# Values of all heads in a phase of their own, through DRAM, in a two-layer decoder trunk

## Chip, core and metric

One of the eight cores of a Trainium2 chip runs the kernel. The metric is the device time of one execution in microseconds (us); before, the median of three runs is 1124.01, from 1123.23 to 1124.56.

## The reference

A sequence of 1024 tokens of width 1024 in float32 goes through a gated short convolution layer and then an attention layer. Only the second is touched. It has 16 heads of 64:

```python
h = _rmsnorm(x, norm_g)
proj = jnp.einsum('bsd,de->bse', h, w_in)      # q | k | v | z | forget
q = _rmsnorm(to_heads(q), q_g); k = _rmsnorm(to_heads(k), k_g); v = to_heads(v)
c = jnp.cumsum(log_sigmoid(f_logit), axis=-1)
s = einsum(q, k) * scale + c[..., :, None] - c[..., None, :]
p = softmax(where(kpos <= qpos, s, neg)); o = einsum(p, v)
x + einsum('bse,ed->bsd', o * silu(z), w_out)
```

## The kernel before

Five engines run instruction lists written by hand; each runs its own in order and waits on counting semaphores. Every float32 operand of a matmul is kept as a rounded part and a rest (hi and lo), and a product is three matmuls: hi by hi, hi by lo, lo by hi. The first layer fills the first 425 us and is not touched.

**The attention layer** works on pairs of heads. *Iteration* `it` (0 to 8) has eight *steps* `i`. It projects pair `it` and, beside it, runs attention for pair `it - 1`; iteration 0 only projects, iteration 8 has no projection and does a part of the output layer ahead in its place (`out_ahead`). The normalised x, transposed, stays on chip as `h_hi` and `h_lo`, with tokens along the columns.

*Projection.* A *unit* is one of q, k, z, v of the pair for one half (512) of the tokens: eight *pieces* `piece` of three matmuls of 128x512, into one of two PSUM banks (`B_PROJ`). Eight units make 64 pieces, eight in each step. VectorE evacuates each unit and multiplies by the token's 1/rms `inv` (`qk_evac`, `vz_evac`). For q and k, ScalarE squares the half (`square`), GpSimd makes the rest of the square, TensorE sums it over a head (`head_square`, two matmuls), ScalarE guesses the inverse root by Ln and Exp (`guess`) and VectorE refines it and scales the half in four operations (`refine`). In between the second and third of these it does the mask and maximum of the *next* step's first softmax (the argument `between`). Then ScalarE (`stack_q_hi`, `stack_k_hi`), VectorE (`stack_q_lo`) and GpSimd (`stack_k_lo`) copy the halves of a head, *side* 0 or 1, into the stacks q1, q2, k1, k2. v comes out of its unit with head columns on partitions, so TensorE transposes it for each side (`transpose_v`, eight transposes of 64x128), and `v_split` and `v_low` write its hi and lo parts to `v_st`.

*Attention.* Steps 0 to 3 are side 0, 4 to 7 side 1. Step `i` treats 2 x 128 query rows against the keys up to them, with t = 3, 2, 1, 0 (`STEPS`): 896 and 1024 keys, 640 and 768, 384 and 512, 128 and 256. For each of the two row blocks: `scores` (TensorE), mask and `row_max` (VectorE), `softmax_exp` (ScalarE), the reciprocal of the sum `invert` (VectorE), `normalise` (GpSimd). With t of 2 or 3 both row blocks use the same two banks, so the second scores wait for the first exponential. One step later the t + 1 *chunks* of the block follow: `transpose_p` on TensorE, `pt_split` (a cast) on ScalarE, `pt_low` (its rest) on VectorE, `pv` (the product with the values) on TensorE. `out_copy`, `out_sum` and `out_gate` put the halves together and multiply by SiLU of z, which `z_silu` makes on ScalarE with a table load before and after it. `split_w` (ScalarE) and `w_low` (GpSimd) make hi and lo of each weight tile; SP issues its load.

The order on TensorE is that of `iteration` from line 851: scores, two pieces, two chunks' transposes, two pieces, the head square, the second scores, then chunk by chunk `pv`, a transpose and a piece. The other engines' `iteration` functions (1241, 1773, 1998, SP's 488) set theirs.

## Time and profile before

| | |
|---|---|
| median of three runs | 1124.01 us |
| profiled execution | 1123.64 us, span 1121.8 |
| busy: TensorE, VectorE, ScalarE, GpSimd | 1101.5, 767.0, 600.9, 576.4 us |
| granted TensorE clock | 1.00 |
| chain that ended last | TensorE 90%, VectorE 4%, ScalarE 2% |
| DMA | 64.53 MB, 58 GB/s over the span |

The span runs from the first to the last instruction. TensorE's busy time counts each matmul from its start to its modelled end, and these overlap; what a matmul costs is read from the distance of two starts. Iteration 0 runs from 431 us to the first scores at 478.3, iterations 1 to 7 follow in 73.8 us each, iteration 8 starts at 994.9.

### The profile page before, as it was taken

How to read it: one execution, taken by the hardware profiler on the slowest of the kernel's cores; microseconds unless marked ns; L12 is line 12 of the kernel's file. 1: busy time of each engine (PE TensorE's matmuls, PEld its weight loads, DVE VectorE, ACT ScalarE, POOL GpSimd, SP SyncE). 2: the span in 40 equal slices, each digit the busy share in tenths (PEclk: the TensorE clock that was granted, in tenths of full speed). 3: DMA queues.
4: the chain of work that ended last, by engine and by line, in shares of the span. 5: the costliest groups of instructions: out<-in, count | busy, mean ns of one | idle time of the engine just before them, and what ended most of it. 6: DMA issues, size and time to landing. Idle time of an engine off the chain costs nothing.

```text
span 1121.8 us, 15527 instructions
## 1 busy us (share of the span) xinstructions
PE 1101.5 (98%) x5562; PEld 918.6 (82%) x5562; DVE 767.0 (68%) x1176; ACT 600.9 (54%) x1014; POOL 576.4 (51%) x396
## 2 busy tenths in 40 slices
PE   6999999999999999999999999999999999989998
PEld 4788888888888887788888888888888888877887
DVE  6997787667766325757777777687677777886641
ACT  5553232323343424676766766757667677676510
POOL 4235665555553646355555555645555545555420
PEclk9999999999999999999999999999999999999999
DMA  6202202120235412110100110101001101012142
GB/s 226 76 0 75 76 1 76 75 75 1 76 108 176 124 45 80 45 53 24 39 21 20 39 39 20 39 21 39 20 20 39 39 20 38 21 38 77 57 169 75
DMA packets 20284, 64.53 MB, mean 58 GB/s; under 512 B 2928, under 2 KB 3056, under 8 KB 20208
## 3 DMA queue, kind: packets, MB, share of 16 engines
q1 hardware_dynamic: 20064, 63.53, 16.9%
q8 instruction: 45, 0.74, 0.3%
q14 instruction: 31, 0.25, 0.1%
q10 hardware_dynamic: 144, 0.00, 0.0%
HBM read 54.88 MB, written 8.65 MB: 57 GB/s over the span
## 4 chain that ended last, share of the span: by engine, by line
PE 90%; DVE 4%; ACT 2%; DMA 1%; issue 1%; POOL 0%; SPq 0%; ACTq 0%; DVEq 0%; POOLq 0%
PE ps L578 37%; PE ps L602 26%; PE ps L685 6%; PE ps L776 6%; PE ps L737 6%; PE ps L757 5%; PE ps L799 1%; PE ps L792 1%; PE ps L709 1%; PE ps L793 1%; DVE b_lo L1407 1%; DMA raw<-in_w_cout 1%; DVE b_lo L1534 1%; PE ps L596 1%; DVE h_lo L1833 1%
## 5 line engine op out<-in xcount | busy, mean ns | idle before, releaser
L578 PE MATMUL ps<-h_hi,w_hi 128*128 128x512 f32 x632 | 262.6, 416 | 0.6 <-DVE h_lo L1833 0.4
L578 PE MATMUL ps<-h_hi,w_lo 128*128 128x512 f32 x632 | 248.2, 393 | 0.0
L578 PE MATMUL ps<-h_lo,w_hi 128*128 128x512 f32 x632 | 248.0, 392 | 0.0
L1896 POOL TENSOR_TENSOR a_lo<-raw,a_hi 128x512 fp32r<-128x512 f32 x94 | 138.3, 1482 | 146.7 <-ACT a_hi L974 146.7
L602 PE MATMUL ps<-b_hi,a_hi 128*128 128x512 f32 x456 | 179.2, 393 | 3.2 <-DVE b_lo L1407 3.1
L602 PE MATMUL ps<-b_hi,a_lo 128*128 128x512 f32 x456 | 177.7, 390 | 0.0
L602 PE MATMUL ps<-b_lo,a_hi 128*128 128x512 f32 x456 | 177.7, 390 | 0.0
L578 PEld LDWEIGHTS ps<-h_hi,w_lo 128*128 128x128 f32 x632 | 118.7, 188 | 26.9
L1978 POOL TENSOR_TENSOR p_small<-p_small,rdenom 128x640 f32<-128x640 f32 (+1 forms) x64 | 71.7, 1120 | 131.0 <-DVE rdenom L1693 130.8
L578 PEld LDWEIGHTS ps<-h_hi,w_hi 128*128 128x128 f32 x632 | 119.3, 189 | 17.2 <-DVE h_lo L1833 1.4
L578 PEld LDWEIGHTS ps<-h_lo,w_hi 128*128 128x128 f32 x632 | 119.6, 189 | 14.6 <-issue 0.2
L1965 POOL TENSOR_TENSOR w_lo<-w_raw,w_hi 128x1024 fp32r<-128x1024 f32 x39 | 94.6, 2425 | 63.0 <-ACT w_hi L946 63.0
L974 ACT ACTIVATE a_hi<-raw 128x512 fp32r<-128x512 f32 x94 | 58.0, 628 | 119.1 <-DMA raw<-in_w_cin 44.4
L1699 DVE TENSOR_TENSOR pt_lo<-ps,pt_hi 128x512 fp32r<-128x512 f32 (+1 forms) x160 | 96.8, 630 | 34.8 <-ACT pt_hi L1200 33.1
L1978 POOL TENSOR_TENSOR p_big<-p_big,rdenom 128x896 f32<-128x896 f32 (+1 forms) x64 | 77.2, 1206 | 54.7 <-DVE rdenom L1693 54.7
L602 PEld LDWEIGHTS ps<-b_hi,a_hi 128*128 128x128 f32 x456 | 85.6, 188 | 23.5 <-DVE b_lo L1407 4.8
L602 PEld LDWEIGHTS ps<-b_lo,a_hi 128*128 128x128 f32 x456 | 85.6, 188 | 18.1 <-issue 0.5
L602 PEld LDWEIGHTS ps<-b_hi,a_lo 128*128 128x128 f32 x456 | 85.6, 188 | 17.9
L1685 DVE TENSOR_REDUCE neg_max<-ps 128x1 f32<-128x896 f32 (+7 forms) x128 | 97.0, 758 | 4.4
L1200 ACT ACTIVATE pt_hi<-ps 128x512 fp32r<-128x512 f32 (+1 forms) x160 | 83.0, 551 | 23.4 <-PE ps L757 21.6
L737 PE MATMUL ps<-k,q 128*128 128x512 f32 (+5 forms) x384 | 90.5, 344 | 2.9 <-ACT p_big L1190 2.9
L737 PEld LDWEIGHTS ps<-k,q 128*128 128x128 f32 x384 | 68.4, 188 | 17.6 <-ACT p_big L1190 5.6
(185 smaller groups left out, 2066.4 us busy)
## 6 DMA issues: line engine op xcount, KB each, us to landing
w_raw<-in_w_ain SPq DMA_DIRECT2D x32, 512.0 KB, 3.5
raw<-in_w_cin SPq DMA_DIRECT2D x28, 512.0 KB, 4.4
xy<-in_x SPq DMA_DIRECT2D x16, 512.0 KB, 4.7
raw<-in_w_cout SPq DMA_DIRECT2D x8, 512.0 KB, 4.5
x_dram<-xy SPq DMA_DIRECT2D x8, 512.0 KB, 4.1
w_raw<-in_w_aout SPq DMA_DIRECT2D x8, 512.0 KB, 4.0
out<-y SPq DMA_DIRECT2D x7, 512.0 KB, 6.9
raw<-in_w_cin SPq DMA_DIRECT2D x8, 256.0 KB, 8.6
```

The costliest lines, as they stand in the source:

```text
L578: last = mm(ps[:, bank, :], st[slot][:, k, :], mov(k)[:, halves(h)], start=(at == 0 and (when or k == 0) and st is w_hi and mov is mov_hi) ...
L602: ins = mm(ps[:, bank, :], st[:, i % RING, k, :], mov[:, k, :], start=(first and st is a_hi and mov is b_hi[b]), stop=(last and st is a_lo ...
L685: ins = mm(ps[:, BANKS[u % 8], :], st[:, i, k % KH, :], mov[Y_SLOT + s][:, 2 * c + h, :], start=(first and k == ks[0] and st is a_hi and m ...
L737: last = mm(ps[:, bank, 0:w], a[:, side, qs:qs + P], b[:, side, c * w:(c + 1) * w], start=(a is q1), stop=(a is q2))
L776: last = mm(ps[:, B_OUT, at + skip:at + 2 * P], v_st[:, side, 2 * c + kp, :], mov[:, g % 2, kp * 2 * P:(kp + 1) * 2 * P - skip], start=(c ...
L974: A(a_hi[:, i % RING, :, :], entry_source(i), ACT.Copy).then_inc(s_ahi, 1)
L1200: A(pt_hi[:, g % 2, 0:w], ps[:, B_PT + g % 2, 0:w], ACT.Copy).then_inc(s_pth, 1)
L1685: v.tensor_reduce(neg_max[:, col:col + 1], src, ax, ALU.max, negate=True).then_inc(s_max, 1)
L1699: TT(pt_lo[:, g % 2, 0:w], ps[:, B_PT + g % 2, 0:w], pt_hi[:, g % 2, 0:w].bitcast(F32), ALU.subtract).then_inc(s_ptl, 1)
L1896: TT(a_lo[:, i % RING, :, :], entry_source(i), a_hi[:, i % RING, :, :].bitcast(F32), ALU.subtract).then_inc(s_alo, 1)
L1965: TT(w_lo[slot][:, :, :], w_raw[:, slot, :, :], w_hi[slot][:, :, :].bitcast(F32), ALU.subtract).then_inc(s_wlo, 1)
L1978: TT(p, p, rdenom[:, col:col + 1].broadcast_to([P, w]), ALU.mult).then_inc(s_pn, 1)
```

## The change

The values leave the projection. After iteration 0, TensorE runs a phase `values` of its own: for two groups of eight heads (512 value columns), for all eight blocks of 128 tokens, `h` is the stationary operand and a slice of the value weights (128x512) the moving one, so the result has tokens on partitions and needs no transpose. All eight PSUM banks accumulate at once; for the first six slices the order is slice by slice, for the last two bank by bank. ScalarE and GpSimd split the slices (`v_slice_high`, `v_slice_low`, three buffers); ScalarE and VectorE empty the banks, multiplying by `inv_col`, a copy of 1/rms with tokens on partitions that goes through DRAM (`v_high`, `v_low`, three buffers `v_out`); ScalarE issues their stores to `v_dram`, in runs of 512 bytes (`v_store`). SP later loads one head's values into `v_st`, 512 KB, per side (`load_v`).

An iteration then has six units, 48 pieces: `PLAN` gives the steps 8, 5, 6, 5, 8, 5, 6, 5 of them. Weight splits are in steps 0, 3, 5; the evacuations of the q and k halves in steps 1, 3, 4, 5 (before 1 to 4), their guesses and refinements in 2, 4, 5, 6 (before 2 to 5). `stack_q_hi` of side 0 moves from early in step 6 to the end of step 4, `stack_k_hi` of side 1 from step 1 to 2, `z_silu` from the end of step 7 to the end of the next iteration's step 1. PSUM bank 7, which took the transposed values too, is left to the head squares.

```diff
+PLAN = ((2, 1, 1, 1, 1, 1, 1), (2, 1, 0, 0, 1, 1, 0), (2, 1, 1, 1, 1, 0, 0), (2, 1, 0, 1, 1, 0, 0))
+UNITS = 6
+UNIT_READ = {1: 0, 3: 1, 4: 2, 5: 3}
+UNIT_NORMED = {2: 0, 4: 1, 5: 2, 6: 3}
+SPLIT_AT = {0: 1, 3: 2, 5: 3}
...
+V_RING = 3
+V_BANKS = (2, 3, 0, 1, 4, 5, 6, 7)
+V_BANKS_K = (2, 3, 4, 5, 6, 7, 0, 1)
...
+                tiles = w_ain[16 * g + 3:16 * g + 16:4]
+                sp.dma_start(vw_raw[:, j % 2, :, :], tiles[:, :, k, :].rearrange("r p c -> p r c"))\
+                    .then_inc(s_vraw[j % 2], 16)
...
+                sp.dma_start(v_st[:, side, :, :].bitcast(F32), v_dram[2 * pair + side]).then_inc(s_vl[side], 16)
...
-                    pe.wait_ge(s_vlo, 2 * pair + side + 1)
+                    pe.wait_ge(s_vl[side], 16 * (pair + 1))
...
+                    if g == 1 and k == 0:
+                        pe.wait_ge(s_vlo, V_BANKS.index(t) + 1)
+                    pe.wait_ge(s_vsl, j + 1)
+                    tokens = slice(t * P, (t + 1) * P)
+                    for st, mov in ((hh, vw_hi), (hh, vw_lo), (hl, vw_hi)):
+                        ins = mm(ps[:, t, :], st(k)[:, tokens], mov[:, j % V_RING, :],
+                                 start=(k == 0 and st is hh and mov is vw_hi), stop=(k == KT - 1 and st is hl))
+                    return ins
+                for g in range(V_GROUPS):
+                    for k in range(KT - 2):
+                        for t in V_BANKS_K:
+                            last = block_product(g, k, t)
+                        last.then_inc(s_vus, 1)
+                    for t in V_BANKS[:-1]:
+                        block_product(g, KT - 2, t)
+                        block_product(g, KT - 1, t).then_inc(s_vd, 1)
+                    block_product(g, KT - 2, V_BANKS[-1]).then_inc(s_vus, 1)
+                    last = block_product(g, KT - 1, V_BANKS[-1])
+                    last.then_inc(s_vd, 1)
...
+                if proj:
+                    plan = PLAN[i % 4]
+                    first = first_piece(i) + sum(plan[:at])
+                    for f in range(first, first + plan[at]):
+                        piece(it, f)
...
+            def v_slice_high(j):
+                act.wait_ge(s_vraw[j % 2], 16 * (j // 2 + 1))
+                if counted(j - V_RING + 1):
+                    act.wait_ge(s_vus, j - V_RING + 1)
+                A(vw_hi[:, j % V_RING, :], vw_raw[:, j % 2, :, :].rearrange("p r c -> p (r c)"), ACT.Copy)\
+                    .then_inc(s_vsh, 1)
+            def v_high(n):
+                t = V_BANKS[n % KT]
+                act.wait_ge(s_vd, n + 1)
+                act.wait_ge(s_icol, 16)
+                if counted(n - V_RING + 1):
+                    act.wait_ge(s_vst[n % V_RING], 16 * (n // V_RING))
+                A(v_out[:, n % V_RING, :, 0:DH], ps[:, t, :].rearrange("p (h d) -> p h d", d=DH), ACT.Copy,
+                  scale=inv_col[:, t:t + 1]).then_inc(s_vhi, 1)
+            def v_store(n):
+                g, t = n // KT, V_BANKS[n % KT]
+                act.wait_ge(s_vlo, n + 1)
+                act.dma_start(v_dram[KT * g:KT * (g + 1), :, t, :].rearrange("h p c -> p h c"),
+                              v_out[:, n % V_RING, :, :].bitcast(F32)).then_inc(s_vst[n % V_RING], 16)
+            def values():
+                for g in range(V_GROUPS):
+                    for j in range(V_RING, KT + 1) if g == 0 else range(KT + 1, V_SLICES):
+                        v_slice_high(j)
+                    for n in range(KT * g, KT * (g + 1)):
+                        v_high(n)
+                        if n > KT * g:
+                            v_store(n - 1)
+                    v_store(KT * (g + 1) - 1)
...
-                    if proj and i % 2 == 0:
-                        n = N_AIN + 4 * it + i // 2 + 1
-                        split_w(n, (N_AIN + i // 2 + 1) % 2, 2 * it + (N_AIN + i // 2 + 1) // 2)
+                    if proj and i in SPLIT_AT:
+                        n = N_AIN + 3 * it + SPLIT_AT[i]
+                        split_w(n, n % 2, n // 2)
...
-                        v_split(it - 1, 0)
                         stack_q_hi(it - 1, 1)
...
-                    if att and i == 1:
-                        v_split(it - 1, 1)
-                        if proj:
-                            stack_k_hi(it - 1, 1)
-                    if not proj and i == 2:
+                    if att and i == 2:
                         stack_k_hi(it - 1, 1)
-                    if proj and 2 <= i <= 5:
-                        guess(it, i - 2)
+                    if proj and i in UNIT_NORMED:
+                        guess(it, UNIT_NORMED[i])
...
-                    if proj and i == (6 if att else 5):
-                        stack_q_hi(it, 0)
+                    if not att and i == 5:
+                        v_slice_high(0)
+                        v_slice_high(1)
+                    if not att and i == 7:
+                        v_slice_high(2)
...
-                    if proj and 1 <= i <= 4:
-                        square(it, i - 1)
-                    if proj and i == 7 and not last:
-                        z_silu(it)
-                    if not proj and i == 1:
+                    if proj and i in UNIT_READ:
+                        square(it, UNIT_READ[i])
+                    if att and i == 1:
                         z_silu(it - 1)
...
+                    if proj and i == 4:
+                        stack_q_hi(it, 0)
...
+            def v_low(n):
+                t = V_BANKS[n % KT]
+                dve.wait_ge(s_vhi, n + 1)
+                STT(v_out[:, n % V_RING, :, DH:P], ps[:, t, :].rearrange("p (h d) -> p h d", d=DH),
+                    inv_col[:, t:t + 1], v_out[:, n % V_RING, :, 0:DH].bitcast(F32), ALU.mult, ALU.subtract)\
+                    .then_inc(s_vlo, 1)
...
-                        vz_evac(it - 1, 7)
-                    if proj and 1 <= i <= 4:
-                        qk_evac(it, i - 1)
+                    if att and proj and i == 0 and it > 1:
+                        z_evac(it - 1, 1)
+                    if proj and i in UNIT_READ:
+                        qk_evac(it, UNIT_READ[i])
...
-                    if proj and 5 <= i:
-                        vz_evac(it, i - 1)
-                    if att and i == 0:
-                        v_low(it - 1, 0)
+                    if proj and i == 7:
+                        z_evac(it, 0)
...
-                    if proj and 2 <= i <= 5:
-                        local = refine(it, i - 2, base, local, i + 1 if att else None)
+                    if proj and i in UNIT_NORMED:
+                        local = refine(it, UNIT_NORMED[i], base, local, i + 1 if att else None)
...
+            z_evac(0, 1)
+            for n in range(2 * KT):
+                v_low(n)
...
+                TT(vw_lo[:, j % V_RING, :], vw_raw[:, j % 2, :, :].rearrange("p r c -> p (r c)"),
+                   vw_hi[:, j % V_RING, :].bitcast(F32), ALU.subtract).then_inc(s_vsl, 1)
```

**Where the orders move.** ScalarE from step 4 to the first cast of step 5, before (w_hi is the weight split, p the exponential, pt_hi the cast, y0 the guess, sq the square, osum `out_copy`):

```order
L1190 ACTIVATE p_big,denom<-ps,neg_max 128x896
L1200 ACTIVATE pt_hi<-ps 128x384
L1305 ACTIVATE y0<-ps,eps_col 128x512
L1307 ACTIVATE y0<-y0 128x512
L1190 ACTIVATE p_big,denom<-ps,neg_max 128x1024
L1316 ACTIVATE sq_raw<-kn 128x512
L1318 ACTIVATE sq_hi<-sq_raw 128x512
L1210 ACTIVATE osum<-ps 64x512
L1190 ACTIVATE p_small,denom<-ps,neg_max 128x640
L1200 ACTIVATE pt_hi<-ps 128x512 x2
```

and with the change:

```order
L1426 ACTIVATE y0<-ps,eps_col 128x512
L1428 ACTIVATE y0<-y0 128x512
L1286 ACTIVATE p_big,denom<-ps,neg_max 128x1024
L1435 ACTIVATE sq_raw<-kn 128x512
L1437 ACTIVATE sq_hi<-sq_raw 128x512
L1315 ACTIVATE q1<-qn 64x1024
L1316 ACTIVATE q2<-qn 64x1024
L1306 ACTIVATE osum<-ps 64x512
L1042 ACTIVATE w_hi1<-w_raw 128x1024
L1286 ACTIVATE p_small,denom<-ps,neg_max 128x640
L1296 ACTIVATE pt_hi<-ps 128x512 x2
```

Two copies to the q stack now stand behind the square and ahead of `out_copy`, a weight split and the exponential of step 5 (640 columns).

VectorE at the same place with the change (newton to qn is `refine` of the second q half, mask and maximum between are those of step 5, L1878 an evacuation):

```order
L1814 RECIPROCAL rdenom<-denom 128x1
L1857 TENSOR_TENSOR newton<-y0 128x512
L1859 SCALAR_TENSOR_TENSOR ps<-ps,newton 128x512
L1800 TENSOR_TENSOR ps<-ps,mask_bf 128x128
L1806 TENSOR_REDUCE neg_max<-ps 128x1
L1863 SCALAR_TENSOR_TENSOR ps<-ps,y0 128x512
L1865 SCALAR_TENSOR_TENSOR qn<-qn,gq,ps 128x512
L1827 TENSOR_TENSOR osum<-ps,osum 64x512
L1878 TENSOR_TENSOR kn<-ps,inv 128x512
```

The last of the four, which writes qn, is what the q copies wait for; in the old order the same half is refined in step 3 and copied in step 6.

ScalarE from step 6 to step 7, before:

```order
L1190 ACTIVATE p_big,denom<-ps,neg_max 128x384
L1200 ACTIVATE pt_hi<-ps 128x512 x2
L1219 ACTIVATE q1<-qn 64x1024
L1220 ACTIVATE q2<-qn 64x1024
L1200 ACTIVATE pt_hi<-ps 128x384
L1190 ACTIVATE p_big,denom<-ps,neg_max 128x512
L1229 ACTIVATE k1<-kn 64x1024
L1230 ACTIVATE k1<-kn 64x1024
L1210 ACTIVATE osum<-ps 64x512
L1190 ACTIVATE p_small,denom<-ps,neg_max 128x128
L1200 ACTIVATE pt_hi<-ps 128x512
```

and with the change:

```order
L1296 ACTIVATE pt_hi<-ps 128x512 x2
L1426 ACTIVATE y0<-ps,eps_col 128x512
L1428 ACTIVATE y0<-y0 128x512
L1296 ACTIVATE pt_hi<-ps 128x384
L1286 ACTIVATE p_big,denom<-ps,neg_max 128x512
L1325 ACTIVATE k1<-kn 64x1024
L1326 ACTIVATE k1<-kn 64x1024
L1306 ACTIVATE osum<-ps 64x512
L1286 ACTIVATE p_small,denom<-ps,neg_max 128x128
L1296 ACTIVATE pt_hi<-ps 128x512
```

Before, the copies to k1 follow in step 6 a refinement of step 5. With the change the guess for that refinement stands a few rows ahead of them, and between guess and copies VectorE refines, with the maximum of step 7 (128 columns) in the middle.

## Rows read from the trace of the kernel before

**Rows 1.** Stretches: iteration 0, one pair, iteration 8, part of it; us, busy (count) by engine, clock, DMA.

```profile
431.40:478.26 46.86, 46.22 (x202) 37.66 (x201) 32.77 (x36) 29.78 (x36) 22.27 (x13) 1.00 0.23 70
699.66:773.46 73.80, 73.80 (x418) 63.15 (x417) 54.50 (x104) 51.82 (x90) 40.42 (x29) 1.00 0.09 30
994.87:1068.67 73.80, 68.26 (x385) 57.12 (x384) 48.97 (x91) 42.40 (x79) 36.59 (x26) 1.00 0.21 65
1000.00:1012.00 12.00, 8.62 (x54) 6.74 (x54) 8.15 (x13) 9.00 (x14) 10.37 (x6) 1.00 0.15 45
```

**Rows 2.** Timeline of TensorE in iteration 0: start, length, line, tiles, [idle before].

```profile
433.00 0.39 PE L578 MATMUL ps<-h_hi,w_lo 128*128 128x512 f32 x1
...
444.36 0.39 PE L578 MATMUL ps<-h_lo,w_hi 128*128 128x512 f32 x1
```

**Rows 3.** Timeline of TensorE, transposes of the values of one side.

```profile
703.35 0.40 PE L578 MATMUL ps<-h_hi,w_lo 128*128 128x512 f32 x1
703.68 0.71 PE L799 MATMUL ps<-ident,v_t 64*128 64x64 f32 x8
704.32 1.20 PE L737 MATMUL ps<-k,q 128*128 128x512 f32 x4
```

**Rows 4.** Timeline of VectorE in one pair.

```profile
747.15 0.29 DVE L1679 TENSOR_TENSOR ps<-ps,mask_bf 128x128 f32<-128x128 f32 x1
747.47 0.82 DVE L1685 TENSOR_REDUCE neg_max<-ps 128x1 f32<-128x640 f32 x1
748.22 0.69 DVE L1742 SCALAR_TENSOR_TENSOR ps<-ps,y 128x512 f32<-128x512 f32 x1
748.94 0.75 DVE L1744 SCALAR_TENSOR_TENSOR kn<-kn,gk,ps 128x512 f32<-128x512 f32 x1
749.60 0.68 DVE L1706 TENSOR_TENSOR osum<-ps,osum 64x512 f32<-64x512 f32 x1
...
750.27 1.26 DVE L1699 TENSOR_TENSOR pt_lo<-ps,pt_hi 128x512 fp32r<-128x512 f32 x2
...
771.96 1.22 DVE L1720 TENSOR_TENSOR q<-qn,q 64x1024 fp32r<-64x1024 f32 x1
```

**Rows 5.** Timeline of ScalarE in one pair.

```profile
746.92 0.59 ACT L1210 ACTIVATE osum<-ps 64x512 f32<-64x512 f32 x1
748.33 0.80 ACT L1190 ACTIVATE p_small<-ps,neg_max 128x640 f32<-128x640 f32 x1 [0.82 <-DVE neg_max L1685]
749.02 0.19 ACT L1190 ACTIVATION_READ_ACCUMULATOR p_small<-ps,neg_max 128x1 f32 x1
749.12 1.07 ACT L1200 ACTIVATE pt_hi<-ps 128x512 fp32r<-128x512 f32 x2
...
750.81 0.69 ACT L1305 ACTIVATE y<-ps,eps_col 128x512 f32<-128x512 f32 x1 [0.61 <-PE ps L793]
751.53 0.63 ACT L1307 ACTIVATE y<-y 128x512 f32<-128x512 f32 x1
...
760.11 1.05 ACT L1219 ACTIVATE q<-qn 64x1024 fp32r<-64x1024 f32 x1
761.06 1.05 ACT L1220 ACTIVATE q<-qn 64x1024 fp32r<-64x1024 f32 x1
```

**Rows 6.** Timeline of ScalarE, SiLU of z and the next weight split.

```profile
772.93 1.06 ACT L1323 ACTIVATE y<-y 128x1024 f32<-128x1024 f32 x1
774.01 1.28 ACT L1324 ACT_TABLE_LOAD   x1
775.30 1.06 ACT L946 ACTIVATE w_hi<-w_raw 128x1024 fp32r<-128x1024 f32 x1
```

**Rows 7.** Waits of TensorE in iteration 8: us in total, times, longest.

```profile
PE ps L737 <- ACT p_big L1190: 2.7, 3, 1.5
```

**Rows 8.** Landing of transfers: of x_dram's tile; of the inputs' loads (page, last figure).

```profile
DMA to landing us min/median/max: 2.6/3.6/7.0
```

```profile
xy<-in_x SPq DMA_DIRECT2D x16, 512.0 KB, 4.7
```

**Rows 9.** Costliest groups (page): busy us, mean ns of one, idle before.

```profile
L1896 POOL TENSOR_TENSOR a_lo<-raw,a_hi 128x512 fp32r<-128x512 f32 x94 | 138.3, 1482 | 146.7 <-ACT a_hi L974 146.7
...
L974 ACT ACTIVATE a_hi<-raw 128x512 fp32r<-128x512 f32 x94 | 58.0, 628 | 119.1 <-DMA raw<-in_w_cin 44.4
```

More of the change, by code:

```diff
@@ L62, with first_piece, v_stores @@
 CHUNKS = 20
+PLAN = ((2, 1, 1, 1, 1, 1, 1), (2, 1, 0, 0, 1, 1, 0), (2, 1, 1, 1, 1, 0, 0), (2, 1, 0, 1, 1, 0, 0))
[3 more added lines that the diff above has]
+SPLIT_AT = {0: 1, 3: 2, 5: 3}
+V_GROUPS = 2
+V_SLICES = V_GROUPS * KT
+V_RING = 3
+V_BANKS = (2, 3, 0, 1, 4, 5, 6, 7)
+V_BANKS_K = (2, 3, 4, 5, 6, 7, 0, 1)
+def first_piece(i):
+    return sum(sum(PLAN[j % 4]) for j in range(i))
+def v_stores(n, i):
+    return (n - i + V_RING - 1) // V_RING
 def keys(t, par):
@@ L292, in hybrid @@
         s_qkraw = sem("qk_evacuated")
-        s_vz = sem("vz_evacuated")
+        s_z = sem("z_evacuated")
+        s_icol = sem("inv_column_landed")
+        s_irow = sem("inv_stored")
+        s_vraw = [sem(f"v_weights_landed{i}") for i in range(2)]
+        s_vsh = sem("v_weights_hi_made")
+        s_vsl = sem("v_weights_lo_made")
+        s_vus = sem("v_slices_used")
+        s_vd = sem("v_units_done")
+        s_vhi = sem("v_hi_made")
+        s_vlo = sem("v_lo_made")
+        s_vst = [sem(f"v_stored{i}") for i in range(V_RING)]
+        s_vl = [sem(f"v_landed{i}") for i in range(2)]
         s_qsq = sem("qk_squared")
@@ L514, in iteration @@
                         c_rows(0, it)
+                        for j in range(3, V_SLICES):
+                            load_slice(j)
+                            if j == 12:
+                                load_v(0, 0)
+                                load_v(0, 1)
+                else:
+                    load_v(pair, 1)
             iteration(0, True, False)
@@ L1343, in _ @@
             iteration(0, True, False, False)
+            values()
             iteration(1, True, True, False)
@@ L1828, in iteration @@
                         add_ahead(0)
+                    if not proj and i == 3:
+                        add_ahead(2)
                 return local
@@ L2029, in _ @@
             iteration(0, True, False)
+            for j in range(V_RING, V_SLICES):
+                v_slice_low(j)
             iteration(1, True, True)
```

232 lines of the change are left out of this document (120 added, 112 removed).

## Prediction

> **What bounds the kernel now.** I read the busy time by stretch first. In the middle of the attention iterations a head pair takes 73.80 us and TensorE is busy for all of it, at a granted clock of 1.00; VectorE has 54.5 us of work in it, ScalarE 51.8, GpSimd 40.4 [rows 1]. So TensorE sets the pace there, and what it does per pair can be priced by its own spacing. One matmul of 128x512 takes 0.227 us of the engine: fifty of them stand between the starts at 433.00 and at 444.36 [rows 2]. The eight small transposes of the values delay the next score matmul from 703.58 (one spacing after the start at 703.35) to 704.32, 0.74 us [rows 3]. The last iteration, with no new projection, is the second thing to see: it gives TensorE 56 pieces of work in place of 64 and no head squares, 7.3 us less, and yet the same 73.80 us pass, with TensorE busy for 68.26 of them [rows 1] and held by exponentials [rows 7]. The slack under the projection is thus small: other engines' chains show as soon as the cover gets thinner.
>
> **The change, part by part.** The profiled execution took 1123.64 us (0.37 under the median of 1124.01); the sum is made on it.
>
> *The values' matmuls* are 48 per pair before and 384 in the new phase, the same number in the same three-product form. The phase costs 384 x 0.227 = 87.2 us of TensorE [rows 2]; no score or softmax runs beside it.
>
> *Iteration 0* has no attention and loses 48 x 0.227 = 10.9 of its 46.86 us [rows 1]. Not all of it: on VectorE the second q half is now evacuated behind the four normalising operations of the first (some 0.7 each [rows 4]), and on ScalarE two slices of value weights (0.63 each by the form in [rows 9]) stand ahead of the last square. I give back 1.5 and take -9.4; ends -11 and -6.
>
> *Feeding the phase.* A slice of 128x512 needs 0.63 on ScalarE and 1.48 on GpSimd [rows 9] and a load, and lasts TensorE 24 x 0.227 = 5.4 us: hidden. The forget gate's stores and the slices stand in one SP queue, but the third slice and later are wanted over 10 us into the phase; hidden too.
>
> *Emptying the phase.* Each of the 16 blocks needs 0.63 on ScalarE, 0.7 on VectorE and a store, with three output buffers, while TensorE ends one every 6 x 0.227 = 1.4 us in each group's last stretch. Three buffers turn in about 2 + store; a 512 KB transfer of the first layer's result to or from DRAM lands in 2.6 to 7.0 us, median 3.6 [rows 8]. These stores are cut into runs of 512 bytes, which no row of that size is; loads in runs of 2 KB took 4.7 [rows 8], though several were queued. I take 4.0, nearer the median. Then the last block of a group is empty about 5.2 us behind TensorE. The second group loses 2.8 in all: its first blocks wait for emptied banks, and its second slice is split on ScalarE only after them. And the first softmax (mask and maximum 1.4, exponential 1.1 at 896 columns, a little over the 1.07 and 0.95 of 640 in [rows 4, 5]) begins when VectorE has done the last block, so the second scores of pair 0 wait 5.2 + 2.5 less the 3.5 of scores and pieces ahead of them, 4.2. Together 7.0; with stores of 2.6 it is 2, with 7.0 it is 18. The Trainium skill ("DMA: Bandwidth & Descriptors", Specifications) puts the smallest run at full rate at 512 bytes. By that rule the store would be as quick as the 3.6 row and the sum 5.0 instead of 7.0; no run here shows it yet.
>
> *The seven full iterations* each lose 48 matmuls (10.9) and two batches of transposes (1.5): 73.8 - 12.4 = 61.4 us if TensorE stays dense. VectorE keeps 54.5 less four operations of 0.68 = 51.8. That would be 84% of the time, by an engine that works in its written order and waits in it. So I followed one pair through the new orders, with the rows' durations and 0.04 us from an end to the next start (748.29 to 748.33 [rows 4, 5]). It waits at these places:
>
> - Step 4 into 5, **5.1 us**. ScalarE now copies the q stack at the end of step 4, so it waits there for the second q half to be normalised; VectorE does that with the maximum for step 5 in the middle of it. After the scores of step 5: 0.75 until VectorE reaches the mask (a reciprocal and two operations follow the exponential that also let the scores start), mask and maximum 1.07, the last two operations 1.47 [rows 4], the two copies 2.0, the copy of the output 0.6 [rows 5], a weight split 1.06 [rows 6], the exponential 0.95 [rows 5], lags 0.05: 7.9. TensorE meanwhile has three pieces (9 x 0.227), eight transposes (some 1.0) and a head square (2 x 0.227), 3.5. It waits 4.4, and 0.7 more later in the step, since the chunks' casts start late.
> - Step 6 into 7, **4.0 us**: the same with the k stack. 0.7 until the mask, mask and maximum of 128 columns 0.55, two operations 1.45, copies 2.05, output 0.6, exponential 0.5, then the first cast 0.6 and its rest 0.7 [rows 4, 5]: 7.1 against 3.1 of cover.
> - Step 2, **2.3 us**: the gate's SiLU with its two table loads, 3.6 [rows 6], stands ahead of the exponential, and the k copies (2.0) and a guess (1.3, [rows 5]) ahead of the third cast.
> - Step 3, **1.9 us**: VectorE got that step's last reciprocal late, and then has four normalising operations, a sum of outputs and an evacuation ahead of the first rest of a cast (0.7 each).
> - The next pair's first scores, **1.5 us**: they wait for VectorE's rest of the q stack (1.22 [rows 4]), now the last thing it does.
> - Step 6, 0.4.
>
> That is 15.2, and a pair takes 61.4 + 15.2 = 76.6 us: 2.8 more than before, times seven 19.6. The bounds: with the two stack copies alone (4.4 and 4.0) a pair takes 69.8, 28 us less over seven; with 4 us more than I found it takes 80.6, 48 more.
>
> *The last iteration* loses 1.5 of transposes but waits already; I take -0.7. The loads of one side (512 KB, like those of [rows 8]) are issued a step or more before their use: 0.
>
> Sum: 1123.6 - 9.4 + 87.2 + 7.0 + 19.6 - 0.7 = **1227 us**.
>
> **Rivals.**
> - *The pairs stay dense* (the other side: faster). Then 1123.6 - 9.4 + 87.2 + 7.0 - 7 x 12.4 - 0.7 = 1121, and 1114 with a seamless phase. For it: nothing waits in a pair now. Against it: the order itself, in which ScalarE cannot pass the copy that waits. It decides where the waits fall under 0.4 us a pair: 84.1 us are added net elsewhere, 86.8 (7 x 12.4) taken out. Chance 3%.
> - *Only the two stack copies wait*; VectorE catches up elsewhere. 1123.6 - 9.4 + 87.2 + 7.0 - 28 - 0.7 = 1180. For it: at 51.8 of 69.8 VectorE has 18 us to spare. Against it: the 3.6 us of the gate stand ahead of an exponential. Chance 17%, the values between it and mine included.
> - *The clock falls in the waits.* In the last iteration's stretch TensorE was busy for 8.62 of 12.00 us and its clock stayed at 1.00 [rows 1], but its longest wait for an exponential there was 1.5 us [rows 7]; the waits of 4 us here are of another size. If a wait puts the engine at 1.2 GHz and five microseconds of work behind it run at half rate, each costs 5, less what the other engines' chains hide, say half: 14 x 2.5 = 35, 1262. The page "TensorE: Matmul & The Clock Gate" of the Trainium skill (Why this matters for your kernels) warns of just such gaps between bursts of matmuls; no row here shows one. Chance 10%.
> - *The stores are slow* (7 us each) and the phase is emptied at their pace: 11 more, 1238. Inside my range; 10%.
>
> **How the numbers follow.** My forecast has 60%, on 1200 to 1250. The range goes down to the second rival, whose lower half I leave out, and up to near the third: 1180 to 1262. A measurement here can tell 0.2%, some 2 us, from no change. Faster by more than that: 0.03, the dense case; within it 0.01; slower 0.96.
>
> **What would show it.** Right: after a stretch of some 36 to 40 us without attention, one of about 87 us in which TensorE runs 384 value matmuls at 0.227; then pairs of 72 to 80 us; in the list of waits TensorE's scores held by exponentials for some 35 us and its value products held by the rests of casts for some 55, and ScalarE's q and k copies waiting for VectorE's normalisation. Wrong: pairs of 62 us; a clock under 1.00; a phase well over 95 us.

## The result and the profile after

The changed kernel takes 1247.63 us (median of four runs, 1246.56 to 1248.84) against 1123.92 of the kernel before beside it: a ratio of 1.110, interval 1.108 to 1.112. The prediction, 1227 with 1180 to 1262, has the direction and most of the size; 20.6 us are missing in it. By its own list, though, one of the signs of being wrong came with it: a granted clock under 1.00, at 0.94 in a pair.

Stretches of the profiled execution (1248.84 us, span 1247.0): length, busy time and count of TensorE, its weight loads, VectorE, ScalarE, GpSimd, then the granted clock, DMA share and GB/s. They are iteration 0 up to the first value matmul, the phase, pair 0, one later pair, and iteration 8:

```profile
431.40:475.92 44.52, 39.27 (x160) 30.52 (x158) 33.07 (x34) 24.77 (x33) 22.47 (x15) 0.96 0.25 72
475.92:566.88 90.96, 88.19 (x386) 71.80 (x384) 11.49 (x15) 19.56 (x30) 20.34 (x15) 1.00 0.44 123
566.88:650.19 83.31, 67.99 (x346) 56.47 (x345) 51.98 (x99) 49.63 (x87) 37.74 (x27) 0.90 0.17 53
806.64:885.06 78.42, 67.59 (x354) 56.25 (x354) 52.43 (x100) 49.08 (x86) 37.85 (x28) 0.94 0.11 35
1120.50:1194.30 73.80, 68.65 (x371) 58.37 (x370) 49.10 (x90) 41.26 (x76) 36.42 (x25) 0.97 0.24 79
```

The first row begins at the same 431.40 as its fellow in [rows 1], but not at the same point of the program, since what stands ahead of iteration 0 ended later here. Iteration 0's first projection matmul, before and with the change:

```profile
431.44 0.79 PE L578 MATMUL ps<-h_hi,w_hi 128*128 128x512 f32 x1
```

```profile
433.21 0.80 PE L653 MATMUL ps<-h_hi,w_hi 128*128 128x512 f32 x1
```

Counted from there, iteration 0 takes 42.7 us where it took 46.8, so it is 4.1 shorter; the phase adds 90.96, and a pair takes 78.4 where it took 73.8 with a third more projection in it. Iteration 8 takes as long as it did.

The page of the changed kernel, matmuls and transfers (columns as in [rows 9] and [rows 8]), then the waits over one pair (us in total, times, longest):

```profile
L851 PE MATMUL ps<-pt_hi,v_st 128*128 128x256 f32 x320 | 93.8, 312 | 48.3 <-DVE pt_lo L1820 48.0
...
L812 PE MATMUL ps<-k,q 128*128 128x512 f32 (+5 forms) x384 | 98.9, 369 | 33.5 <-ACT p_small L1286 26.2
...
v_dram<-v_out ACTq DMA_DIRECT2D x16, 512.0 KB, 3.6
v_st<-v_dram SPq DMA_DIRECT2D x16, 512.0 KB, 3.8
```

```profile
PE ps L851 <- DVE pt_lo L1820: 6.8, 5, 3.6
...
PE ps L812 <- ACT p_small L1286: 3.8, 1, 3.8
ACT k L1325 <- DVE kn L1865: 3.5, 1, 3.5
...
ACT q L1315 <- DVE qn L1865: 2.8, 1, 2.8
```

TensorE, never idle in a pair before, now waits for exponentials and rests of casts, and the two longest waits stand next to ScalarE's waits for the refinement, where the prediction put them. Timelines of ScalarE, VectorE and TensorE around them (start, length; idle before in brackets):

```profile
854.18 1.06 ACT L1315 ACTIVATE q<-qn 64x1024 fp32r<-64x1024 f32 x1 [2.81 <-DVE qn L1865]
...
857.78 0.79 ACT L1286 ACTIVATE p_small<-ps,neg_max 128x640 f32<-128x640 f32 x1
...
876.07 1.06 ACT L1325 ACTIVATE k<-kn 64x1024 fp32r<-64x1024 f32 x1 [3.47 <-DVE kn L1865]
877.14 1.05 ACT L1326 ACTIVATE k<-kn 64x1024 fp32r<-64x1024 f32 x1
878.22 0.59 ACT L1306 ACTIVATE osum<-ps 64x512 f32<-64x512 f32 x1
878.83 0.37 ACT L1286 ACTIVATE p_small<-ps,neg_max 128x128 f32<-128x128 f32 x1
```

```profile
851.93 0.82 DVE L1806 TENSOR_REDUCE neg_max<-ps 128x1 f32<-128x640 f32 x1
...
853.40 0.75 DVE L1865 SCALAR_TENSOR_TENSOR qn<-qn,gq,ps 128x512 f32<-128x512 f32 x1
```

```profile
858.71 0.44 PE L812 MATMUL ps<-k,q 128*128 128x384 f32 x1 [3.75 <-ACT p_small L1286]
...
880.65 0.55 PE L851 MATMUL ps<-pt_hi,v_st 128*128 128x256 f32 x1 [3.62 <-DVE pt_lo L1820]
```

The maximum for the exponential at 857.78 was ready some 5 us sooner (it stands inside the refinement that ends at 854.15): only the queue of ScalarE held it, two copies that waited and behind them the output's copy and a weight split. The clock fell with both waits, here in one pair (columns as above):

```profile
859.30:862.70 3.40, 3.27 (x15) 2.78 (x14) 2.34 (x4) 2.14 (x5) 2.10 (x2) 0.50 0.00 0
862.71:879.77 17.06, 14.32 (x85) 12.20 (x84) 12.26 (x25) 10.08 (x21) 5.31 (x4) 1.00 0.07 16
879.78:886.59 6.81, 5.94 (x19) 5.13 (x20) 4.71 (x8) 2.00 (x4) 4.45 (x4) 0.50 0.11 43
```

0.50 is the lower level, 1.2 GHz. The first of the two falls begins 0.6 us behind the wait of 3.75 us, the second inside the wait of 3.62, 0.9 before its end; 17 us at 1.00 lie between.

### The profile page after: what moved, and what is told of

It reads as the page before. It is cut to its first block, busy times and chain, and to the rows that moved or that the text cites. A ratio compares the mean times of both kernels' runs of the same rounds, so it can differ in the third digit from the quotient of the medians.

```text
span 1247.0 us, 15319 instructions
## 1 busy us (share of the span) xinstructions
PE 1139.8 (91%) x5434; PEld 936.3 (75%) x5434; DVE 766.9 (62%) x1160; ACT 599.7 (48%) x1022; POOL 573.4 (46%) x404
## 4 chain that ended last, share of the span: by engine, by line
PE 60%; DVE 13%; ACT 10%; issue 8%; DMA 2%; POOL 1%; ACTq 0%; SPq 0%; DVEq 0%
PE ps L677 18%; PE ps L653 16%; PE ps L760 7%; PE ps L905 6%; PE ps L851 4%; PE ps L812 4%; DVE neg_max L1806 3%; PE ps L832 3%; ACT pt_hi L1296 2%; DVE pt_lo L1820 2%; DMA v_dram<-v_out 1%; ACT p_small L1286 1%; ACT p_big L1286 1%; DVE ps L1800 1%; ACT w_hi L1042 1%
## 5 line engine op out<-in xcount | busy, mean ns | idle before, releaser
L653 PE MATMUL ps<-h_hi,w_hi 128*128 128x512 f32 x504 | 214.7, 426 | 0.3 <-DVE qn L1878 0.2
L653 PE MATMUL ps<-h_hi,w_lo 128*128 128x512 f32 x504 | 202.5, 402 | 0.0
L653 PE MATMUL ps<-h_lo,w_hi 128*128 128x512 f32 x504 | 202.3, 401 | 0.0
L851 PE MATMUL ps<-pt_hi,v_st 128*128 128x256 f32 x320 | 93.8, 312 | 48.3 <-DVE pt_lo L1820 48.0
L812 PE MATMUL ps<-k,q 128*128 128x512 f32 (+5 forms) x384 | 98.9, 369 | 33.5 <-ACT p_small L1286 26.2
L851 PEld LDWEIGHTS ps<-pt_hi,v_st 128*128 128x128 f32 x320 | 67.5, 211 | 69.5 <-issue 43.8
L2081 POOL TENSOR_TENSOR w_lo<-w_raw,w_hi 128x1024 fp32r<-128x1024 f32 x31 | 74.0, 2386 | 94.4 <-ACT w_hi L1042 94.4
L653 PEld LDWEIGHTS ps<-h_hi,w_lo 128*128 128x128 f32 x504 | 97.5, 193 | 22.3
L653 PEld LDWEIGHTS ps<-h_hi,w_hi 128*128 128x128 f32 x504 | 99.0, 196 | 12.9 <-DVE qn L1878 0.7
L653 PEld LDWEIGHTS ps<-h_lo,w_hi 128*128 128x128 f32 x504 | 98.6, 196 | 11.8 <-issue 0.2
```

Of the source, the lines that this page charges most:

```text
L653: last = mm(ps[:, bank, :], st[slot][:, k, :], mov(k)[:, halves(h)], start=(at == 0 and (when or k == 0) and st is w_hi and mov is mov_hi) ...
L812: last = mm(ps[:, bank, 0:w], a[:, side, qs:qs + P], b[:, side, c * w:(c + 1) * w], start=(a is q1), stop=(a is q2))
L851: last = mm(ps[:, B_OUT, at + skip:at + 2 * P], v_st[:, side, 2 * c + kp, :], mov[:, g % 2, kp * 2 * P:(kp + 1) * 2 * P - skip], start=(c ...
L2081: TT(w_lo[slot][:, :, :], w_raw[:, slot, :, :], w_hi[slot][:, :, :].bitcast(F32), ALU.subtract).then_inc(s_wlo, 1)
```

## Experiments

Where the time went is read from *half steps*: from the first score matmul of a row block to that of the next, mean of pairs 1 to 5, in us. 5a runs from the first scores of step 5 to its second, 5b from there to step 6. Half steps that no run moved by 0.7 or more from the changed kernel are left out; the columns are the kernel before, the changed one, and the runs.

| | before | changed | e1 | e2 | e3 | e4 | e5 | e6 | e7 | e10 | e11 | e12 |
|---|---|---|---|---|---|---|---|---|---|---|---|---|
| 0a | 4.66 | 4.54 | 4.20 | 5.99 | 5.07 | 3.99 | 3.99 | 5.22 | 4.00 | 4.00 | 4.94 | 5.69 |
| 2b | 4.99 | 5.69 | 5.69 | 5.69 | 5.69 | 5.69 | 5.69 | 4.09 | 4.10 | 4.78 | 4.10 | 4.78 |
| 3b | 3.94 | 4.21 | 4.21 | 4.21 | 4.21 | 4.21 | 4.20 | 3.81 | 3.80 | 3.12 | 3.80 | 3.12 |
| 5a | 4.69 | 8.30 | 4.39 | 8.29 | 4.39 | 8.30 | 4.39 | 4.39 | 4.39 | 4.39 | 4.39 | 4.38 |
| 5b | 6.14 | 6.58 | 5.58 | 7.25 | 5.58 | 5.56 | 5.59 | 5.58 | 5.59 | 5.59 | 5.59 | 5.59 |
| 7b | 3.97 | 8.41 | 8.35 | 6.87 | 6.88 | 8.25 | 5.20 | 6.88 | 5.18 | 4.50 | 5.87 | 6.16 |
| pair | 73.8 | 78.4 | 73.2 | 78.9 | 72.6 | 76.8 | 69.8 | 71.4 | 68.4 | 67.8 | 70.1 | 71.2 |
| run, us | 1123.9 | 1247.6 | 1213.4 | 1246.6 | 1207.9 | 1236.2 | 1189.9 | 1198.8 | 1179.2 | 1173.7 | 1184.1 | 1188.7 |

**e1, q copies later.** In `iteration` of ScalarE:

```diff
                         square(it, UNIT_READ[i])
+                    if proj and att and i == 5:
+                        stack_q_hi(it, 0)
...
-                    if proj and i == 4:
+                    if proj and not att and i == 4:
                         stack_q_hi(it, 0)
```

> One edit to the changed kernel: in the seven full iterations ScalarE makes the two q stack copies at the end of step 5, behind that step's second exponential, last casts and square, instead of at the end of step 4. My theory (a copy that waits for the refinement holds up the exponential queued behind it): the second scores of step 5 wait under 1 us instead of 3.7, the 3.4 us at half clock behind that wait are gone, 3 to 6 us less a pair, 1206 to 1227 us. Rival 1 (VectorE is the pace, the wait comes back one step later, in front of step 6): under 1 us less a pair, 1240 to 1248. Rival 2 (only the order of waiting changes but the clock still falls in step 5): the wait goes, the clock stays at 0.5 there, 2 to 3 us less, 1227 to 1234.

1213.4 us, 34.3 less than the changed kernel, 4.9 a pair. 5a falls by 3.9 us to 4.39 and 5b by 1.0; one of the two clock falls of a pair is gone. The theory holds: what the copies cost was the work queued behind them, not their own 2.1 us, which are still made.

**e2, k copies later**; **e3, both.**

```diff
+                    if proj and att and i == 7:
+                        stack_k_hi(it, 0)
...
-                    if proj and i == 6:
+                    if proj and not att and i == 6:
                         stack_k_hi(it, 0)
```

> One edit to the changed kernel: in the seven full iterations ScalarE makes the two k stack copies in step 7, behind that step's first exponential and the two casts, instead of at the end of step 6. My theory: TensorE's value product of step 7 waits under 1 us instead of 3.6, the 6.8 us at half clock that follow (3.4 us of work) are gone, and 4 to 7 us less a pair: 1199 to 1220 us. Rival (the k stack is now late for the next pair's first scores, which wait for the copies and GpSimd's rest): of the 3.6 us at least 2 come back at the first scores of the next pair, and the clock falls there instead: 0 to 3 us less a pair, 1227 to 1248.

> Both moves (q copies at the end of step 5, k copies in step 7). My theory, the two waits are separate: the gains add, 8 to 13 us less a pair, pairs of 66 to 70 us at a granted clock of 1.00, 1157 to 1192 us. Rival (VectorE's written order is the pace whatever ScalarE does): the waits turn up at other steps and pairs stay over 74 us, 1217 us or more.

e2: 1246.6 us, the rival's case. The wait of step 7 fell from 3.62 to 0.65 us, and the next pair's first scores wait instead. TensorE, VectorE and GpSimd there:

```profile
886.86 0.44 PE L812 MATMUL ps<-k,q 128*128 128x448 f32 x1 [3.26 <-DVE q L1843]
```

```profile
882.65 2.56 DVE L1838 TENSOR_TENSOR y<-osum,y 64x512 f32<-64x512 f32 x1
885.24 0.16 DVE L1816 RECIPROCAL rdenom<-denom 128x1 f32<-128x1 f32 x1
885.43 1.22 DVE L1843 TENSOR_TENSOR q<-qn,q 64x1024 fp32r<-64x1024 f32 x1
```

```profile
882.29 2.37 POOL L2107 TENSOR_TENSOR k<-kn,k 64x1024 fp32r<-64x1024 f32 x1 [1.50 <-ACT k L1326]
```

VectorE's rest of the q stack comes last, behind a gating product that takes 2.56 us (0.94 in the changed kernel at 882.26) and ends 0.55 us after GpSimd's operation. e3 gives 1207.9, between the two theories. The gains of e1 and e2 do add up (34.3 and 1.0 us; 39.8 came, and behind the second wait the clock now falls in some pairs only), but e2's is next to nothing: the second wait is one chain to the next pair's start, whichever member stands where.

**e4, the clock.** 15 matmuls of a zero tile ahead of the second scores of step 5, 15 ahead of step 7's first value product; the waits stay.

```diff
+            def fill(bank, n):
+                for _ in range(n):
+                    mm(ps[:, bank, :], zeros[:, :], hh(KT - 1)[:, halves(0)], start=False, stop=False)
...
+                    if proj and att and i == 5:
+                        fill(B_PROJ, FILL)
                     if att:
                         scores(it, i, 1)
+                    if proj and att and i == 7:
+                        fill(B_PROJ + 1, FILL)
```

> The changed kernel with its waits as they are, but in each full iteration TensorE runs 15 matmuls of a zero weight tile (3.4 us of work, adding zeros to the projection's bank) just ahead of the second scores of step 5, and 15 more just ahead of step 7's first value product, where it waited 3.7 and 3.6 us. Theory of the clock (the falls to 0.5 behind these two waits cost work time): the clock stays at 1.00 in the pairs; the falls last 3.4 and 6.8 us a pair, half of that is 5.1 us of lost work, of which 2 to 5 us a pair are on the path: 1213 to 1234 us. Rival (the work behind the waits is hidden by the other engines' chains, so the clock is free): 1243 to 1252 us, with the clock at 1.00 all the same. If the clock still falls, matmuls of zeros don't hold it up, and the run says nothing on the price.

1236.2 us, 11.5 less, in between. One pair, columns as above:

```profile
801.50:878.30 76.80, 71.00 (x382) 58.08 (x383) 52.47 (x100) 49.13 (x86) 37.90 (x28) 1.00 0.12 36
```

The clock is 1.00 and a pair 1.6 us shorter, at 5b (1.0) and at the next 0a (0.55), with 5a unchanged and 7b 0.16 shorter. That is the clock's price here: of the 5.1 us lost at half rate two thirds were hidden by the chains beside it.

**e5, q rest early**; **e6, k copies of the other side early**; **e7, both**, all on e3. e5 is in VectorE's `iteration`, e6 in ScalarE's:

```diff
+                    if proj and i == 7 and att and not last:
+                        stack_q_lo(it, 0)
                     if proj and i == 7:
                         z_evac(it, 0)
...
-                    if proj and i == (6 if last else 7):
+                    if proj and i == (6 if last else 7) and (last or not att):
                         stack_q_lo(it, 0)
```

```diff
-                    if att and i == 2:
+                    if att and i == (1 if proj else 2):
                         stack_k_hi(it - 1, 1)
```

> The kernel with both copies moved (q copies at the end of step 5, k copies in step 7: 1207.9 us), and VectorE makes the rest of the q stack in step 7 right behind the two casts' rests instead of last of all. There the next pair's first scores waited 3.3 to 3.9 us for that rest, and a gating product ahead of it took 2.56 us instead of 0.94 while GpSimd made the rest of the k stack. My theory: the wait falls to what GpSimd's rest of the k stack sets, about 1 us, and the gating product's length no longer matters: 2.5 to 3.5 us less a pair, 1183 to 1191 us. Rival (GpSimd's rest of the k stack ends as late, or the slow gating product now holds the last maximum and exponential): under 1.2 us less a pair, 1199 to 1208 us.

> The kernel with both copies moved (1207.9 us), and ScalarE makes the k stack copies of the second side in step 1, behind its first two casts, where it waits 1.6 us for a transposition, instead of in step 2 between its second and third cast. In step 2 TensorE loses 2.2 us in front of the third value product, in step 3 1.75 us in front of the first. Theory (one cause: copies and guess ahead of the third cast of step 2, and VectorE's whole chain in step 3 starts late behind that cast): both losses fall under 0.7, 2.5 to 3.5 us less a pair, 1183 to 1191 us. Rival (VectorE's own list in step 3 sets that wait, as the prediction had it, 1.9 us): only the loss of step 2 goes, 1.3 to 2 us less a pair, 1194 to 1199 us.

> Both moves together on top of the two copies: q rest early, k copies of the second side in step 1. If the places are independent, the gains add: 5 to 7 us less a pair than 72.6, pairs of 65.5 to 67.5, clock at 1.00 in the pairs, 1159 to 1173 us. Rival (VectorE's 52 us and ScalarE's 49 us in a pair are too dense by then, waits turn up elsewhere): 1174 us or more. No theory has it under the 1124 us of the kernel before: that needs pairs of 61.4.

e5: 1189.9 us, 2.6 a pair less, as its theory had it; the first scores now wait 1.59 us for GpSimd's rest of the k stack, and the clock is 1.00 in pairs 1 to 6. e6: 1198.8 us, the rival's band: 2b loses 1.6 us, 3b only 0.4. Most of step 3's wait (1.0 of 1.4 us is left) is VectorE's own list (refinement, sum, evacuation), which runs there without a gap, as the prediction had it, and not an echo of the late cast in step 2. e7: 1179.2 us; the gains of e5 (18.0) and e6 (9.1) add to 27.0, and 28.7 came, so the two places are independent; the time lies above the theory's band because e6 gave less than hoped.

**e8, the ends of the phase**, on e7: iteration 0's cast and value slices behind its last square; pair 0's first maximum and exponential ahead of the last block. **e9**, on e8: iteration 0's q copies at step 5 too.

```diff
+                        if n == 2 * KT - 1:
+                            softmax_exp(1, 0, 0)
                         v_high(n)
...
                         square(it, UNIT_READ[i])
+                    if not att and i == 5:
+                        forget(1)
+                        v_slice_high(0)
+                        v_slice_high(1)
...
                 v_low(n)
+                if n == 2 * KT - 3:
+                    row_max(1, 0, 0)
```

```diff
-                    if proj and att and i == 5:
+                    if proj and i == 5:
                         stack_q_hi(it, 0)
```

> The same as the three moves, and the two ends of the new phase: in iteration 0 ScalarE makes one cast of the forget gate and the first two slices of value weights behind the last square instead of ahead of it (TensorE's last head square waited 3.9 us), and at the end of the phase the first maximum and exponential of pair 0 stand ahead of the last block's cast and rest (the second scores waited 4.5 us). Theory: 2 to 4 us from the first with half a clock stretch, 3 to 5 us from the second: 5 to 9 us less than the run beside it with three moves. Rival (iteration 0 is held by VectorE's scan, the end by the stores): under 2 us less.

> The kernel with the three moves and the changed phase ends (1175.3 us), and in iteration 0 too ScalarE makes the two q stack copies behind the last square, not at the end of step 4. There they waited for the refinement of the second q half, and a weight split and the guess for the first k half stood behind them; the last head square waited 3.4 us for VectorE's refinement of that k half. Theory (the same mechanism as in the pairs: 2.1 us of copies ahead of a guess): that wait falls to 1 to 1.5 us, 2 to 3.5 us less with the half clock stretch behind it, 1171.5 to 1173.5 us. Rival (VectorE's scan of the forget gate, 2.3 us, and the refinement's length hold it): under 1 us less.

e8: 1175.3 us, 3.9 less, between the two. Pair 0 is 2.2 us shorter; iteration 0's wait fell only from 3.9 to 3.4. e9: 1175.8, no difference that the time tells, as the rival had it, but the trace has the wait. Waits of TensorE in iteration 0, then VectorE's scan of the forget gate and GpSimd beside it, e9; the last row is the scan in the changed kernel:

```profile
PE ps L862 <- DVE kn L1870: 1.9, 1, 1.9
PE ps L862 <- POOL sq_lo L2108: 1.2, 1, 1.2
```

```profile
457.51 4.24 DVE L1790 TENSOR_TENSOR_SCAN p_big<-y,p_big 16x1024 f32<-16x1024 f32 x1
```

```profile
457.20 2.41 POOL L2090 TENSOR_TENSOR w_lo<-w_raw,w_hi 128x1024 fp32r<-128x1024 f32 x1
```

```profile
460.02 2.27 DVE L1785 TENSOR_TENSOR_SCAN p_big<-y,p_big 16x1024 f32<-16x1024 f32 x1
```

From the end of TensorE's last sum ahead of iteration 0 to the first value matmul 39.3 us pass, in e8 41.6 and in the changed kernel 42.1. So the copies ahead of the guess were part of what held iteration 0. What holds it in e9 is what the rival named: the weight split comes sooner with the copies gone, the scan runs beside GpSimd's rest of it and takes 2 us longer, and the refinement that the last head square waits for (1.9 us) stands behind the scan. Why the time did not follow is open (e9's last iteration ran some 2 us longer in the profiled execution).

**e10, cover**, on e9, one piece from steps 2 and 6 to 3 and 7. **e11**, on e9, VectorE makes the k rest in step 7 in place of GpSimd. **e12**, on e10, GpSimd's k rest waits for the first copy alone.

```diff
-PLAN = ((2, 1, 1, 1, 1, 1, 1), (2, 1, 0, 0, 1, 1, 0), (2, 1, 1, 1, 1, 0, 0), (2, 1, 0, 1, 1, 0, 0))
+PLAN = ((2, 1, 1, 1, 1, 1, 1), (2, 1, 0, 0, 1, 1, 0), (2, 1, 0, 1, 1, 0, 0), (2, 1, 1, 1, 1, 0, 0))
```

```diff
                     if proj and i == 7 and att and not last:
                         stack_q_lo(it, 0)
+                        stack_k_lo(it, 0)
```

```diff
-                A(k1[own, side, :], kn[own, :], ACT.Copy)
+                A(k1[own, side, :], kn[own, :], ACT.Copy).then_inc(s_khi, 1)
...
-                pool.wait_ge(s_khi, 2 * pair + side + 1)
+                pool.wait_ge(s_khi, 2 * (2 * pair + side) + 1)
```

> The same as the run beside it with iteration 0's copies moved, and one projection piece (0.68 us of TensorE) is moved from steps 2 and 6 to steps 3 and 7, ahead of their first value product. Per pair TensorE loses 1.35 us in step 3 and 2.7 in step 7, 0.6 in step 2 and 0.4 in step 6. Theory of thin cover: both longer losses shrink by about 0.7 and the shorter ones grow by less, 0.5 to 1.3 us less a pair, 4 to 9 us. Rival (chains through VectorE are the pace, a piece only moves the wait): within 2 us of the run beside it.

> The same as the run beside it with iteration 0's copies moved, and in the full iterations but the last VectorE makes the rest of the first side's k stack (64x1024, 1.22 us by its own rest of the q stack) in step 7, where GpSimd took 2.4 to 2.5. The next pair's first scores wait 1.6 us for GpSimd there. Theory: they wait 0.3 to 0.6 instead, 1 to 1.3 us less a pair, 6 to 9 us. Rival (VectorE's last maximum and the exponential behind it come 1.2 us later and hold the pair's start or step 0): within 2 us, or slower.

> The kernel with the moved piece (1173.7 us; pairs of 67.82), and GpSimd's rest of a k stack waits for the first of ScalarE's two copies, the one it reads, instead of both. At the next pair's first scores TensorE loses 2.0 us there, behind GpSimd's rest of the k stack, which started when the second copy (1.06 us) had ended. Theory (that chain: refinement, exponential, casts, copy, rest, is the last one there): the rest ends 1.06 us sooner, 0.8 to 1.1 us less a pair, pairs of 66.7 to 67.0, 1166 to 1169 us. Rival (the rest is stretched when it runs beside VectorE's rest of the q stack, both 64x1024 from and to the same memory, or the q rest is stretched and the last exponential with it): pairs within 0.4 us of 67.82, 1171 us or more.

e10: 1173.7 us (1.044 of the kernel before, interval 1.042 to 1.045), the shortest of all, and only 2.1 below e9, about the rival's bound; the trace has 0.6 a pair less. Steps 2 and 3 kept their length: the wait of step 2 grew by what that of step 3 lost, 0.7. Step 6 became 0.6 shorter and step 7 took its piece into a wait; only that one paid. The table of pieces serves iteration 0 too, and there the move cost: from its last sum to the first value matmul 42.4 us pass, 3.0 more than in e9, with a wait of 3.4 us at the last head square and the clock at 0.50 for 6.8 us from 465.29 on. e11 is slower by 8.4 us, as its rival said: the last exponential comes later, and it holds the next pair's first scores (2.3 us, 1.6 in e9); behind four of six such waits the clock falls, and 0a is 5.6 there, 4.0 behind the other two. e12 is slower by 15.0, by its rival's mechanism. VectorE and GpSimd at step 7, first in e10, then in e12:

```profile
903.78 1.22 DVE L1846 TENSOR_TENSOR q<-qn,q 64x1024 fp32r<-64x1024 f32 x1
```

```profile
904.71 2.52 POOL L2114 TENSOR_TENSOR k<-kn,k 64x1024 fp32r<-64x1024 f32 x1 [1.53 <-ACT k L1326]
```

```profile
916.41 3.32 DVE L1846 TENSOR_TENSOR q<-qn,q 64x1024 fp32r<-64x1024 f32 x1
```

```profile
916.25 2.39 POOL L2114 TENSOR_TENSOR k<-kn,k 64x1024 fp32r<-64x1024 f32 x1 [0.45 <-ACT k L1325]
```

```profile
921.86 0.44 PE L812 MATMUL ps<-k,q 128*128 128x448 f32 x1 [3.24 <-ACT p_small L1286]
```

GpSimd starts 0.16 us ahead of VectorE instead of 0.93 behind it, and VectorE's 1.22 us become 3.32, ending 1.09 after GpSimd's end. The last maximum and exponential queue behind it, and TensorE waits 3.24 us. That makes 7b 1.7 us longer, and the clock adds to it: it falls with four of six such waits, and 0a is 5.6 to 6.8 there, 4.0 behind the other two.

## Why the prediction came out as it did

**Right: the phase.** 87.2 for its matmuls and 2.8 in the middle make 90.0; it took 90.96. Pair 0 was put 4.2 above the others and came out 4.9 above; its second scores waited 4.5, and the clock fell there too, for 6.8 us from 572.57 on. The stores landed in 3.6 us (4.0 taken). As the rule of the Trainium skill cited there had it ("DMA: Bandwidth & Descriptors", Specifications), their runs of 512 bytes cost them nothing beside the 3.6 of [rows 8]. The two ends together cost 8.7 for 7.0, so quicker stores did not bring the 5.0 that the prediction gave for them; by its own three points (2, 7.0 and 18 for stores of 2.6, 4.0 and 7.0) that figure should have been 5.6.

**Right: the mechanism in the pairs.** Pairs of 76.6 were predicted; at a clock of 1.00 (e4) they take 76.8. The largest wait, step 4 into 5 at 5.1, is 4.9 by e1, clock included (4.4 at the scores: 3.9). The 0.7 later in the step did not come: the 1.0 that e1 takes out of 5b is the clock's, for 5b is as short in e4, where the copies stay (5.56, in e1 5.58). Step 2 (2.3) and step 3 (1.9): e6 took 1.6 out of the one, and left most of the other to VectorE. But *step 6 into 7* (4.0) and *the next pair's first scores* (1.5) are not two causes: with the k copies gone (e2) the pair was as long as before, and only with the q rest moved as well (e5) did 7b fall. As one term of 5.5 they were right (7b is 3.05 shorter in e5 than in e4, and TensorE still waits 0.65 and 1.59 there in e5: 5.3); as two, each with its remedy, not. That the sum comes within 0.2 is in part luck. Without the clock, step 4 into 5 was put 1.2 too high, and the dense pair too low: in e4's pair TensorE is busy for 64.2 us without its 30 filling matmuls (71.00 less 30 x 0.227), not 61.4. Busy time counts each matmul to its modelled end; where the 2.8 lie was not taken apart.

**Missed: the clock, as an addition.** It was a rival of its own, 1262 us at 10%, with 35 us for 14 waits. The falls came in every pair, two in each, but cost 11.5 us in all by e4, some 0.8 each where 2.5 was put. The page "TensorE: Matmul & The Clock Gate" of the Trainium skill, cited there, warned rightly. The step that failed is to set the clock against the forecast: the forecast's own waits of 4 us brought the falls with them, so their price belonged into the sum.

**Missed: iteration 0.** -9.4 was taken, within -11 to -6; it was -4.1. With the values' 10.9 us of matmuls gone, its last head square waited 3.9 us. Timelines of ScalarE, VectorE and TensorE in the changed kernel:

```profile
460.13 1.06 ACT L1315 ACTIVATE q<-qn 64x1024 fp32r<-64x1024 f32 x1 [1.82 <-DVE qn L1865]
461.10 1.04 ACT L1316 ACTIVATE q<-qn 64x1024 fp32r<-64x1024 f32 x1
462.05 1.05 ACT L1042 ACTIVATE w_hi<-w_raw 128x1024 fp32r<-128x1024 f32 x1
463.00 0.66 ACT L1426 ACTIVATE y<-ps,eps_col 128x512 f32<-128x512 f32 x1
```

```profile
464.36 1.75 DVE L1857 TENSOR_TENSOR newton<-y 128x512 f32<-128x512 f32 x1 [1.49 <-ACT y L1428]
```

```profile
468.98 0.47 PE L862 MATMUL ps<-sq_hi,mean_h 128*128 128x512 f32 x1 [3.90 <-POOL sq_lo L2099]
```

It is the same copy ahead of a guess as in the pairs, which the prediction followed there and not here; it counted the evacuation and the slices (1.5). e8 took 0.5 us and e9 2.3 more of it out of the trace, which makes -6.9, inside the range. Of the 2.5 that are left to -9.4, VectorE's scan beside GpSimd is 2.0 by its rows in e9; no run took that out.

**The other terms.** Iteration 8 from its first scores to the end: 126.5 against 127.0, -0.4 where -0.7 was put. In the profiled executions the sum is 21.5 us short: the clock has 11.1 of them (7 x 1.58), iteration 0 5.3, the stretch ahead of it 1.8 (unchanged; over the kernels here it ends anywhere from 430.7 to 433.2), and the phase, pair 0, the other pairs and iteration 8 3.3. The dense case (1121) did not come in sight: after five moves in the pairs one takes 67.8, not 61.4, and the kernel is 4.4% behind the one before. Ahead of pair 0's first scores 86.9 us are added (90.96 less 4.1); to pay for them the seven pairs would have to give 12.4 us each, which is all that a dense pair gives, and the best run's gave 6.0.

## What to carry to other kernels

Work that keeps the pacing engine busy also covers the other engines' chains; take it out, and price the pair again from the order of each queue: an operation that waits is charged with everything queued behind it. Move it behind what is ready, then look where the chain surfaces next, as e2 and e3 show. And where a forecast contains waits of several microseconds of TensorE, put the clock's fall into the sum, not beside it. Before an operation is moved sooner, look at what the other engine of VectorE and GpSimd runs then: e9 and e12 lost to that.
